# Rows of peer_v from the second group's last tiles on, and the first row of a later step in front of the difference

### What does this kernel compute?

```python
def block(args):                      # PEER: 8 heads x 16 picks = 128 experts for each token
    xt, it, gt = args                 # tokens, their experts' numbers, gates
    u = jnp.take(u_tab, it, axis=0)
    act = jax.nn.gelu(jnp.einsum('pd,pkd->pk', xt, u)) * gt
    vv = jnp.take(v_tab, it, axis=0)
    return jnp.einsum('pk,pkd->pd', act, vv)
```

### What does the change do?

The 256 rows of `peer_v` no longer begin in U2. In the last four tiles of U1 (steps 12 to 15) there are now 1, 1, 2 and 2 of them, and two in each tile of U2, 22 in all; the other 234 are spread over V0 to V14. `gelus(0)` and its ScalarE half move from behind U1 to step 12 and the start of step 13, since the rows need its result. In each step from U2 on, half of the step's rows, rounded up, now stand in front of the difference, and the rest where all of them stood.

```diff
-V_ROWS_FROM = 2
+V_ROWS_FROM = 3
+
+EARLY_FROM = 2 * GROUP - 4
+EARLY = [1, 1, 2, 2] + [2] * GROUP
 ...
     first, last, total = (0, U_ROWS_END, U - OWN[-1] - sum(ROWS.values())) if i <= U_ROWS_END else (
-        V_ROWS_FROM, ROWS_END, N_ROWS - U)
+        V_ROWS_FROM, ROWS_END, N_ROWS - U - sum(EARLY))
 ...
             for t in range(PICKS_AT, 2 * GROUP):          # ScalarE
+                if t == EARLY_FROM + 1:
+                    gelu_tanhs(0)
                 if t % 2:
                     d_copies(t // 2)
 ...
-            gelu_tanhs(0)
 ...
-                if t < 2 * GROUP - 4:                     # VectorE, U0 and U1
-                    rows(rows_in_segment(0, t - PICKS_AT, 2 * GROUP - 4 - PICKS_AT))
+                if t < EARLY_FROM:
+                    rows(rows_in_segment(0, t - PICKS_AT, EARLY_FROM - PICKS_AT))
+                else:
+                    if t == EARLY_FROM:
+                        gelus(0)
+                    rows(EARLY[t - EARLY_FROM])
             gelu_of(2 * PAIRS_G - 1)
-            gelus(0)
             for t in range(2 * GROUP, len(TILES)):        # VectorE, U2 to V15
                 kind, g, j = TILES[t]
                 if (kind, j) == ("V", GROUP - 1):
                     sum_up(g)
+                due = EARLY[t - EARLY_FROM] if t < 3 * GROUP else rows_in_segment(t // GROUP, j, GROUP)
+                rows(due - due // 2)
                 if t + SPLIT_AHEAD < len(TILES):
                     tile_split_lo(t + SPLIT_AHEAD)
 ...
-                rows(rows_in_segment(t // GROUP, j, GROUP))
+                rows(due // 2)
```

### What does the profiler show before the change?

One profiled execution on the slowest core, in us unless ns is written; L12 is line 12 of the kernel. 1 busy time (PEld: TensorE's weight loads), 2 busy tenths in 40 slices (PEclk: granted clock), 3 DMA queues, 4 the chain that ended last, 5 costly groups with the idle time before them and its releaser, 6 DMA issues.

```text
span 3554.5 us, 56410 instructions
## 1 busy us (share of the span) xinstructions
PE 3304.1 (93%) x24502; PEld 2868.6 (81%) x24502; DVE 2863.3 (81%) x3400; ACT 1038.2 (29%) x1127; POOL 983.3 (28%) x516
## 2 busy tenths in 40 slices
PE   8999999899889996688999889999999999999998
PEld 6889987788778886644888877888888888888887
DVE  3885645499899769966699877888998989999998
ACT  2552223111122001100000443434344444444443
POOL 0000000012411332223122003344444445454452
PEclk9999999999989999898999999999999999999999
DMA  3442225588888997689788668899999999999996
GB/s 136 143 143 89 86 79 201 196 336 310 304 322 339 400 408 253 235 314 389 282 330 334 229 242 309 347 386 384 381 389 384 378 378 386 389 393 393 397 403 265
DMA packets 177271, 1071.93 MB, mean 302 GB/s; under 512 B 16256, under 2 KB 49152, under 8 KB 49408
## 3 DMA queue, kind: packets, MB, share of 16 engines
q0 software_dynamic: 73728, 536.90, 38.8%
q1 hardware_dynamic: 100992, 514.64, 37.9%
q10 hardware_dynamic: 2304, 16.78, 1.1%
HBM read 1047.29 MB, written 20.97 MB: 301 GB/s over the span
## 4 chain that ended last, share of the span: by engine, by line
PE 45%; DVE 35%; DMA 9%; issue 7%; ACT 3%; POOL 1%; DVEq 0%; SPq 0%; ACTq 0%
PE bank L712 11%; DVE acc L1394 8%; DVE gath L1388 7%; PE bank L748 4%; PE bank L973 4%; DMA gath<-in_peer_u,pick_i 3%; PE bank L1010 3%; PE bank L1012 3%; PE bank L1011 3%; PE bank L708 2%; PE bank L709 2%; PE bank L710 2%; DVE ring_r L1839 2%; PE bank L982 2%; PE bank L984 2%
## 5 line engine op out<-in xcount | busy, mean ns | idle before, releaser
L1926 POOL DMA_INDIRECT gath<-in_peer_v,pick_i x256 | 643.1, 2512 | 886.9 <-DVE acc L1394 788.5
L712 PE MATMUL bank<-hT,ring 128*128 128x256 f32 (+1 forms) x3680 | 811.8, 381 | 6.3 <-ACT hT L1115 3.0
L1926 POOL DMA_INDIRECT gath<-in_peer_u,pick_i x256 | 340.0, 1328 | 1622.9 <-DVE dots L1388 886.7
L712 PEld LDWEIGHTS bank<-hT,ring 128*128 128x128 f32 x3680 | 696.0, 190 | 111.7 <-ACT hT L1115 3.2
L1388 DVE CUSTOM_DVE_ANT_0 gath<-gath,h 128x2048 f32<-128x2048 f32 x256 | 583.2, 2291 | 82.7 <-DMA gath<-in_peer_u,pick_i 77.2
L1394 DVE SCALAR_TENSOR_TENSOR acc<-gath,gates,acc 128x2048 f32<-128x2048 f32 x256 | 600.6, 2346 | 7.7 <-DMA gath<-in_peer_v,pick_i 4.7
L982 PE MATMUL bank<-h_r,S_r 128*128 128x256 f32 x1664 | 473.0, 284 | 36.2 <-DVE S L1879 17.6
L983 PE MATMUL bank<-hT_r,S_r 128*128 128x256 f32 x1664 | 469.5, 282 | 0.0
L1010 PE MATMUL bank<-S_r,yT_r 128*128 128x512 f32 x1024 | 402.4, 393 | 26.5 <-DVE ring_r L1839 12.6
L1012 PE MATMUL bank<-S_r 128*128 128x512 f32 x1024 | 400.2, 391 | 0.0
L1329 ACT ACTIVATE S_r<-ring 128x2048 fp32r<-128x2048 f32 x142 | 270.4, 1911 | 286.3 <-PE bank L1012 103.2
(11 more groups left out here) (317 smaller groups left out, 5358.5 us busy)
## 6 DMA issues: line engine op xcount, KB each, us to landing
ring<-in_w_in SPq DMA_DIRECT2D x96, 1024.0 KB, 4.9
ring<-in_peer_uT SPq DMA_DIRECT2D x84, 1024.0 KB, 9.8
ring<-in_peer_v SPq DMA_DIRECT2D x78, 1024.0 KB, 8.2
ring<-in_wq SPq DMA_DIRECT2D x64, 1024.0 KB, 6.1
ring<-in_w_out SPq DMA_DIRECT2D x32, 1024.0 KB, 6.3
ws<-in_peer_v SPq DMA_DIRECT2D x24, 1024.0 KB, 8.1
ws<-in_peer_uT SPq DMA_DIRECT2D x22, 1024.0 KB, 10.9
S<-in_peer_v SPq DMA_DIRECT2D x22, 1024.0 KB, 7.5
```

Source lines behind the costliest of these rows:

```text
L712: mm = pe.matmul(banks[i % 4][:, 0:n], ring[:, slot, k * P:(k + 1) * P], rhs(k), start=(k == 0), stop=(k == KT - 1))
L1926: pool.indirect_dma_start(gath[:, slot, :], None, A[("peer_u", "peer_v")[table]], bass.IndirectOffsetOnAxis(ap=pick_i[:, b, k:k + 1], axis ...
```

### What were the times without the change?

| | |
|---|---|
| time, median of 3 runs | 3558.7 us (3558.04 to 3560.31) |
| the profiled execution's own time | 3556.33 us |
| its span in the profile | 3554.5 us |
| TensorE busy | 3304.1 us (93%) |
| VectorE busy | 2863.3 us (81%) |
| ScalarE busy | 1038.2 us (29%) |
| GpSimd busy | 983.3 us (28%) |
| moved by DMA | 1071.93 MB, mean 302 GB/s |
| mean granted TensorE clock | 0.976 |

### What was expected?

From V0 on it saw DMA, VectorE and TensorE near their limits and put TensorE's waiting down to DMA first. A gain of 25 us and a loss of 7 summed to -18 us, giving 3540 us, between 3520 and 3559.

### What happened to the run time?

Change in run time: -0.35%.

The changed kernel takes 3542.12 us (median of 14 runs, 3537.99 to 3548.61), the kernel before on the same chips 3555.89 us (14 runs, 3547.72 to 3565.12). The ratio is 0.9965, 95% interval 0.9954 to 0.9977: 12.4 us faster by the ratio, 13.8 us between the two medians.

A forecast was written before the change was run, and what follows sets the result against it.

The forecast's parts named there:

- 25 us won in the late groups: From V0 on: 14 fewer rows free 37 us of DMA time, of which 25 us count, capped by TensorE's own pace.
- 7 lost ahead of them: Before the late groups: some 5 us reach TensorE in U1 and about 2 us more at V0's start.
- fewer bytes for the DMA engines: From V0 on: 14 rows fewer are 14.7 MB, or 37 us at 397 GB/s.
- the row fills VectorE's wait for ScalarE's copy: From U2 on: the row in front of the difference fills this wait; counted as nothing.
- TensorE's waits for the sums at a group's end would stay: Late groups: these waits of TensorE, like late differences, remain after the change.
- a wait of 0.4 us a tile: Late stretch: TensorE needs 5.44 us for a V tile, so some 0.4 us is waiting, put down to DMA first.
- 5 were expected: U1: VectorE's idle time hides one row but not the gelu chain; some 5 us reach TensorE.
- the 4 us of the forecast: U1: the gelu chain waits for ScalarE behind its gate copies, some 4 us, an estimate.
- 2 us were expected: V0's start: another row stands ahead of the gates, costing TensorE about 2 us.
- most of the rows' transfers in U2 were free: U2: DMA is busy only 0.63 to 0.66, so most of the moved rows' transfer costs nothing there.

### Why the sum came out near and its reasons did not

The forecast was 3540 us: 25 us won in the late groups (from V0, the first group of `peer_v` tiles, to V15) and 7 lost ahead of them, in U1, the second group of `peer_u` tiles, and at V0's start, right behind the third, U2. Measured were 3542.12 us, a ratio of 0.9965 (0.9954 to 0.9977), some 12 us won. The range held the time. But in the traces the late groups won 34.4 us and the part ahead of them lost 17.3, so two terms were too small, by 9 and by 10 us, on either side of the sum. That they cancel was luck, and the reason given for the gain, fewer bytes for the DMA engines, was wrong.

**The main cause: the row in front of the difference.** A row is the gather of 1 MB and VectorE's multiply-add on it; the difference is the VectorE instruction that makes the lower part of a tile and needs ScalarE's copy of the upper one. With nothing but the new order of the two, all rows from U2 on as before, the kernel ran at 0.9965 (0.9950 to 0.9981) of its former time, which is all that the change as a whole measured. The forecast had named the effect, that the row fills VectorE's wait for ScalarE's copy, and put it at nothing; it also held that TensorE's waits for the sums at a group's end would stay. VectorE's idle time in 1240 us of the late groups fell from 103.2 to 88.6 us (ahead of the differences from 46.1 to 40.4, ahead of the gelu's first step from 14.0 to 6.5). So VectorE came sooner to those sums: in the traces it began the first of a group some 5.1 us after the matmul that it needs had ended, a mean of V0 to V14, and 2.1 us with the new order alone. TensorE's waits for the sums fell from 17.6 us to 1.6, all its idle time in the 1240 us from 54.2 to 44.1, and the time from V0's first matmul to the last one by 16.6 us. What made the matmuls between the waits take the other few us less was not followed.

**Early rows: won and given back.** With the early rows alone the kernel ran at 0.9976 (0.9963 to 0.9990), an interval that overlaps with that of the order: the late groups took 27.4 us less, near the 25 that were forecast, though not by DMA, and U1 and V0's start gave much of that back. So either part by itself gives most of what the two give: on top of the early rows the order adds 0.1%, not clear of noise, and on top of the order the early rows are worth nothing that these runs show: order and early rows together win 34.4 us in the late groups, 17.8 more than the order alone, and lose 17.3 ahead of them. The gains of the two parts do not add up in the late groups, since they take away the same waits: TensorE's idle time in the 1240 us fell from 54.2 us to 33.1 with the early rows alone, to 44.1 with the order alone and to 30.3 with both, and its waits for the sums from 17.6 us to 8.3, 1.6 and none.

**Why the late groups gain: not DMA.** The forecast read the limit off a DMA share of 1.00 at 397 GB/s and priced 14 rows by their bytes, 37 us. It put a wait of 0.4 us a tile down to DMA, where TensorE's idle time in the late groups of the kernel before, 54 us over 232 tiles, is 0.23 us a tile, all but 0.6 us of the total behind VectorE by the profile. With 14 of the rows from V0 to V14 fetching 64 numbers in place of 2048, and VectorE's work untouched, the time was 0.9994 (0.9979 to 1.0009) of before: 14.2 MB were worth nothing clear of noise. With the multiply-adds of the same rows cut to 64 columns instead, it was 0.9980 (0.9964 to 0.9997), and with both cut 0.9982 (0.9964 to 0.9999). The step that failed is the one from a full DMA share to a DMA limit. The amount of VectorE's work was no full limit either, if the nearer one by the traces: of some 31 us taken from it 7 came back in the time and 14.9 in the late groups, where the gathers gave 4.1. The intervals of the times overlap. The Trainium skill, Perfetto Trace Analysis, section "Identifying the Most-Contended Engine", says that for DMA the HBM utilization should be used instead of the occupancy, which 16 DMA engines make misleading. On the occupancy the late groups agree: its share was 0.98 when 14.2 MB less gave 0.9994. That throughput tells more no run here shows.

**U1: the size as forecast.** The part of U1 that got the gelu and the first rows lost 5.2 us where 5 were expected. TensorE's step 13 (a step is a tile), whose one-hot tiles VectorE makes behind the gelu chain, took 21.86 us from the start of its matmuls to those of the next step where it had taken 17.37; within the chain VectorE waited 1.96 and 0.44 us for ScalarE, less than the 4 us of the forecast. Step 15, behind two rows in a step, took 0.7 us more.

**V0's start: six times the forecast.** 2 us were expected, 12.1 measured (a pause of 20.48 us in place of 8.40). The forecast held that most of the rows' transfers in U2 were free, since DMA was busy only 0.63 to 0.66 of the time there. But two rows and a tile, 3.1 MB, in each 6.9 us would take 455 GB/s, an estimate from these figures, and with the DMA engines busy 1.00 of the time from 2130 to 2186 us 406 GB/s came. So the rows of U2 ran some 4 to 5 us apart, nearly each waiting up to 2.6 us for its gather, and VectorE came late to the gates that V0 needs. With the gathers of U2's rows cut to 64 numbers the pause was 10.43 us and the kernel ran at 0.9936 (0.9915 to 0.9957); the 2.0 us that then remain over the 8.40 are what the forecast had reckoned with. The step that failed is to take a mean idle share for room without setting the bytes against the time.

**What stays open.** 14 rows fewer by an early start gain 27 us in the late groups, 14 rows taken out in place only 16 to 19. A guess was the steps that carry two rows (24 before, 10 after). Taking out the second row of 14 such steps gave 0.9954 (0.9938 to 0.9970), taking out as many single rows 0.9981 (0.9967 to 0.9994): it points that way, but the late groups took 1345.5 and 1348.1 us in the two, and neither came to 27 us. The late start of V0, with tiles and gathers waiting ready, is not the source as far as the traces go: with the early rows alone the first sum of V3 came 290.6 us after V0's first matmul, before 291.2 us after it, so the gain arises later; and with U2's gathers cut V0 started 2.0 us late and not 12.1, and the late groups still took 32.3 us less.

### What carries over to other kernels?

Where an engine works in order and its next instruction waits for another engine, put work that is ready in front of it: here that alone gave 0.35%. A DMA share near 1.00 does not by itself make DMA the limit; the cheap test is to shrink some transfers and leave the rest alone. Here it gave nothing in the late groups and 10 us in U2, at a share of 0.98 and of 1.00. Work that moves to a stretch with idle engines still needs its data there in time: set its bytes against the time of each tile, and do not go by the mean load of the DMA engines.

### What did the runs show of the hardware beyond what was expected?

With two gathers of 1 MB beside one 1 MB tile asked for in each 6.9 us, the DMA engines were busy 1.00 of the time and moved 406 GB/s, and the gathers came some 4 to 5 us apart. In the late groups of the kernel before the DMA engines were busy 0.98 of the time at 385 GB/s, and 14.2 MB less brought that to 0.96 and 375 GB/s and the time to 0.9994.
